# First output projection of a hybrid decoder step: its own schedule, four heads split early, conditioning tiles ahead, sample states last

### Which function is being tuned?

```python
def hgrn2_mixer(h, w_in, lb, norm_w, w_out, s0):
    ...
    o, s = gated_linear_recurrence(hd(jax.nn.silu(q), HG_KEY), hd(k.astype(h.dtype), HG_KEY),
                                   hd(i, HG_VAL), hd(log_f, HG_KEY), s0)
    o = head_rms_norm(o, norm_w.reshape(HG_HEADS, HG_VAL)).reshape(B, T, HG_DIM) * jax.nn.silu(g)
    return o @ w_out, s
...
    cs = jax.nn.silu(c)
    for l in range(DEPTH):
        mod = (cs @ w_ada[l] + b_ada[l])[:, None, :]
        sh1, sc1, g1, sh2, sc2, g2 = jnp.split(mod, 6, axis=-1)
        h = x * (1.0 + sc1) + sh1
        ...
        x = layer_norm(ALPHA * x + (1.0 + g1) * y, ln_w[l, 0], ln_b[l, 0])
        h = x * (1.0 + sc2) + sh2
        y = jnp.square(jax.nn.relu(h @ w_up[l])) @ w_down[l]
```

### Which lines change?

The first output projection gets a schedule of its own on each engine, and the second keeps the shared one. Heads 0 to 3 are split into two new buffers (`oh`, `ol`) at the end of the last pair's iteration, for which ScalarE and VectorE have that iteration outside the loop. All 32 conditioning tiles stand among the first five products and are turned at once ahead of the seventh product. The four sample-state matmuls come after it, one ahead of each of the next four products, and the first eight products alternate between the two first panels.

```diff
-HGO = Stage(HG, 1, 32, {1: 4, 2: 4, 3: 4, 4: 4, 9: 4, 14: 4, 19: 4, 24: 4}, emptied_by="V" * 8)
+HGO = Stage(HG, 1, 32, {0: 4, 1: 6, 2: 10, 3: 8, 4: 4}, emptied_by="V" * 8)
...
-OUT_ORDER = [(0, 0), (0, 1), (0, 2), (1, 0), (1, 1), (1, 2), (0, 3), (1, 3)] + [
+OUT_ORDER = [(0, 0), (1, 0), (0, 1), (1, 1), (0, 2), (1, 2), (0, 3), (1, 3)] + [
...
+    ol = mem.put("ol", [P, 4, T], F32R, at=act0)
...
TensorE:
+        def hg_last_state(x):
+            pn, (h, half_) = HG_PAIRS - 1, divmod(x, 2)
+            pe.wait_ge(H["s_masked"], 2 * pn + h + 1)
+            if x == 0:
+                pe.wait_ge(H["ps_read"], pn + 1)
+            elif x == 1:
+                pe.wait_ge(ada_copied, ADA_HGO)
+            elif x == 2:
+                pe.wait_ge(mod_ready, ADA_HGO)
+            else:
+                pe.wait_ge(H["ss_read"], 4 * pn + 1)
+            mm((b4, b5, b7, b4)[x][:, :], hg["ts"][:, 2 + h, :],
...
+        def hgo_fill(first, last):
+            if first == 0:
+                pe.wait_ge(H["level_read"], 9 * HG_PAIRS - 1)
+            for i in range(first, last):
+                ada(HGO, 0, i, i % KB, b5, 256 * (i // KB), i % KB == 0)
+        def hgo_product(s, between=None):
+            p, t = OUT_ORDER[s]
+            if s in (0, 2, 4, 6):
+                pe.wait_ge(a_ready, 4 * 1 + t + 1)
+            gemm(HGO, 0, s, p, t, *((hg["oh"], ol) if t == 0 else (a_hi, a_lo)), between=between)
+        def hg_out_projection():
+            pn = HG_PAIRS - 1
+            hg_level(pn, 6, False)
+            hgo_product(0, lambda: hg_level(pn, 7, False))
+            hgo_fill(0, 4)
+            hg_level(pn, 8, False)
+            hgo_product(1, lambda: [hgo_fill(4, 8), hg_turn(pn, 0), hg_sample_turn(pn)])
+            hgo_fill(8, 10)
+            hg_turn(pn, 1)
+            hg_read_out(pn)
+            hgo_product(2, lambda: [hgo_fill(10, 18), hg_out_head(pn, 0)])
+            hgo_fill(18, 20)
+            hg_sum(pn, 0)
+            hg_prompt_state(pn)
+            hgo_product(3, lambda: [hgo_fill(20, 24), hg_out_head(pn, 1)])
+            hgo_fill(24, 28)
+            hg_sum(pn, 1)
+            hgo_product(4, lambda: hgo_fill(28, 32))
+            hgo_product(5)
+            pe.wait_ge(H["o_read"], 2 * HG_PAIRS)
+            ada_turn(ADA_HGO, [b7[:, i * P:(i + 1) * P] for i in range(4)], hg["ada"])
+            hgo_product(6)
+            for x in range(4):
+                hg_last_state(x)
+                hgo_product(7 + x)
+            for s in range(11, 32):
+                hgo_product(s)
...
ScalarE:
+        def hg_iteration(n, last_n=False):
...
             level_exp(H, hg, n, 7)
+            if last_n:
+                act.wait_ge(H["o_ready"], 4)
+                F(hg["oh"][:, :, :], o_buf[:, 0:4, :], ACT.Copy).then_inc(a_high, 1)
             panel_done(HG, n, 15)
...
-        out_first(HGO)
-        out_projection(HGO, lambda s: hg_step(HG_PAIRS, s, False, True))
+        def hg_out_projection():
+            pn = HG_PAIRS - 1
+            level_exp(H, hg, pn, 8)
+            silu_exp(H, 2 * pn + 2, hg["g"][:, :, :])
+            act.wait_ge(tile_done, HGO.w0)
+            split_o(1)
+            cast(HGO, 0, 3)
+            key_exp(H, hg, pn)
+            act.wait_ge(H["o_ready"], 12)
+            split_o(2)
+            cast(HGO, 0, 4)
+            hg_turned(pn, 0)
+            hg_sample_turned(pn)
+            cast(HGO, 0, 5)
+            hg_turned(pn, 1)
+            hg_read_out(pn)
+            hg_out(pn, 0)
+            cast(HGO, 0, 6)
+            hg_rstd(pn, 0)
+            hg_out(pn, 1)
+            cast(HGO, 0, 7)
+            hg_rstd(pn, 1)
+            hg_prompt_state(pn)
+            act.wait_ge(H["o_ready"], 2 * HG_PAIRS)
+            split_o(3)
+            cast(HGO, 0, 8)
+            act.wait_ge(ada_used, HGO.ada_tile(0, 2 * KB))
+            act.wait_ge(ada_turned, ADA_HGO - 1)
+            F(hg["ada"][:, :], b5[:, :], ACT.Copy).then_inc(ada_copied, 1)
+            for s in range(6, 32):
+                cast(HGO, 0, s + AHEAD)
+                if s in (9, 11):
+                    hg_store(pn, (s - 9) // 2)
...
VectorE:
+            if last_n:
+                dve.wait_ge(a_high, 4 * 1 + 1)
+                V.tensor_tensor(ol[:, :, :], o_buf[:, 0:4, :], hg["oh"][:, :, :].bitcast(F32), ALU.subtract
+                                ).then_inc(a_ready, 1)
             silu_lin(H, 2 * n + 2, hg["g"][:, :, :], panel(HG, 3))
...
+        def hg_out_projection():
+            pn = HG_PAIRS - 1
+            hg_read(pn, 6, True)
+            level_mul(H, hg, pn, 8)
+            silu_mul(H, 2 * pn + 2, hg["g"][:, :, :], panel(HG, 3), HG, pn, 3)
+            hg_read(pn, 7, True)
+            low_part(1, 1, o_buf[:, 4:8, :])
+            split(HGO, 0, 3)
+            hg_read(pn, 8, True)
+            hg_key_mul(pn)
+            low_part(1, 2, o_buf[:, 8:12, :])
+            split(HGO, 0, 4)
+            hg_spread(pn)
+            hg_sample_split(pn)
+            split(HGO, 0, 5)
+            split(HGO, 0, 6)
+            hg_scale(pn, 0)
+            split(HGO, 0, 7)
+            hg_scale(pn, 1)
+            low_part(1, 3, o_buf[:, 12:16, :])
+            split(HGO, 0, 8)
+            hg_masked(pn)
+            mod_update(1, 0, 2, ADA_HGO, [b7[:, 0:256], b7[:, 256:512]])
+            for s in range(6, 32):
+                split(HGO, 0, s + AHEAD)
+                if s and s - 1 in OUT_DONE:
+                    p = OUT_DONE.index(s - 1)
+                    dve.wait_ge(tile_done, HGO.tile(0, s - 1) + 1)
+                    residual(HGO, 0, p, 0, 2, p)
+                if 7 <= s <= 10:
+                    hg_state(pn, s - 7, (b4, b5, b7, b4)[s - 7])
```

More of the change, by code:

```diff
@@ L175 @@
 MLP1 = Stage(GLO, 4, 64, emptied_by="A" * 8 + "V" * 8)
-ADA_HG, ADA_HGO, ADA_LN0, ADA_MLP0, ADA_LOW = 5, 13, 15, 16, 20
-OUT_ORDER = [(0, 0), (0, 1), (0, 2), (1, 0), (1, 1), (1, 2), (0, 3), (1, 3)] + [
+ADA_HG, ADA_HGO, ADA_LN0, ADA_MLP0, ADA_LOW = 5, 13, 14, 15, 19
+OUT_ORDER = [(0, 0), (1, 0), (0, 1), (1, 1), (0, 2), (1, 2), (0, 3), (1, 3)] + [
     (p, t) for p in range(2, 8) for t in range(4)]
@@ L264, in build_program @@
         ("hg.tm", [P, 2, 4, P]), ("hg.ts", [96, 4, P], F32R), ("hg.vsm", [96, 2, NB, P], F32R), ("hg.sq", [P, T]),
-        ("hg.s0", [P, 2, NB, P]), ("hg.sp", [P, 2, P]), ("hg.ada", [P, 256]),
+        ("hg.s0", [P, 2, NB, P]), ("hg.sp", [P, 2, P]), ("hg.ada", [P, 512]), ("hg.oh", [P, 4, T], F32R),
         ("hg.qz", [P, 2, 2, 4 * 36]), ("hg.os", [P, P]), ("hg.sel", [P, 2, NB // 2, 2, TB])])
@@ L769, in hg_prompt_state @@
             last.then_inc(H["ps_done"], 1)
+        def hg_last_state(x):
[10 more added lines that the diff above has]
+            mm((b4, b5, b7, b4)[x][:, :], hg["ts"][:, 2 + h, :],
+               hg["vsm"][:, h, 4 * half_:4 * half_ + 4, :].rearrange("p b v -> p (b v)"), start=True, stop=True
+               ).then_inc(H["ss_done"], 1)
         def hg_sample_state(pn, x, ada_count):
@@ L790, in hg_step @@
             if prev:
-                if s == 0 and not own:
-                    hg_level(pn, 6, False)
-                elif s == 1:
+                if s == 1:
                     hg_level(pn, 7, False)
@@ L834, in hg_iteration, with out_projection @@
                     hg_level(n, 0, True)
-        def out_projection(st, tail, event, after=None):
+        def hgo_fill(first, last):
[35 more added lines that the diff above has]
+                hgo_product(s)
+        def out_projection(st, tail, event):
             for s, (p, t) in enumerate(OUT_ORDER):
@@ L839, in out_projection @@
                     tail(2 * s)
-                if s < 3 or s == 6:
+                if s in (0, 2, 4, 6):
                     pe.wait_ge(a_ready, 4 * event + t + 1)
@@ L843, in out_projection @@
                     tail(x) for x in ((2 * s + 1,) if s < 5 else (11, 12) if s == 5 else ())])
[L844 to L861, removed]
         def layer_norm(i, event, filler=None):
@@ L915, in _ @@
             hg_iteration(n)
-        out_projection(HGO, lambda s: hg_step(HG_PAIRS, s, False, True), 1, hgo_ada)
+        hg_out_projection()
         layer_norm(0, 2, ln0_ada)
@@ L1295, in hg_ada_copy, with hg_turned, hg_sample_turned, hg_read_out @@
                 act.wait_ge(ada_turned, count - 1)
-            F(hg["ada"][:, :], bank[:, 0:256], ACT.Copy).then_inc(ada_copied, 1)
+            F(hg["ada"][:, 0:256], bank[:, 0:256], ACT.Copy).then_inc(ada_copied, 1)
+        def hg_turned(pn, h):
+            act.wait_ge(H["turned"], 2 * pn + h + 1)
+            F(hg["tm"][:, h].rearrange("p a c -> p (a c)"), b6[:, :], ACT.Copy).then_inc(H["turned_read"], 1)
+        def hg_sample_turned(pn):
+            act.wait_ge(H["s_turned"], pn + 1)
+            F(hg["ts"].rearrange("p a c -> p (a c)"), b7[0:96, :], ACT.Copy).then_inc(H["s_turned_read"], 1)
+        def hg_read_out(pn):
+            act.wait_ge(H["or_done"], pn + 1)
+            F(hg["os"][:, :], b4[:, 0:P], ACT.Copy).then_inc(H["or_read"], 1)
```

(123 more changed lines are left out.)

### What did one profiled run look like?

How to read it: one execution, slowest core, us unless ns; L and a number is a source line. 1 busy time by engine, 2 the same in 40 slices (tenths; PEclk the granted TensorE clock), 3 DMA queues, 4 the chain that set the end, 5 groups by cost and what they waited for, 6 DMA issues and landing times.

```text
span 3210.9 us, 66713 instructions
## 1 busy us (share of the span) xinstructions
PE 3072.6 (96%) x26916; PEld 2861.5 (89%) x26916; DVE 1722.1 (54%) x2402; ACT 1302.9 (41%) x1691; POOL 305.3 (10%) x306
## 2 busy tenths in 40 slices
PE   6899999989999999999999899999989999999998
PEld 3689898878799999999998788987979999999997
DVE  2377776664544444444445566665464454454444
ACT  1355555552433333333333544444354343343433
POOL 0022211110200000000001201110130000000001
PEclk8899999999999999999999999999989999999998
DMA  9998787867777577676776665665435555555551
GB/s 346 318 297 260 244 254 253 262 223 248 271 250 257 191 246 233 212 248 212 235 249 214 209 228 160 195 228 179 145 117 166 165 165 167 166 166 165 165 167 66
DMA packets 541631, 685.58 MB, mean 214 GB/s; under 512 B 22225, under 2 KB 469257, under 8 KB 541065
## 3 DMA queue, kind: packets, MB, share of 16 engines
q1 hardware_dynamic: 484402, 625.43, 59.8%
q10 hardware_dynamic: 56960, 56.21, 5.3%
HBM read 650.88 MB, written 30.67 MB: 212 GB/s over the span
## 4 chain that ended last, share of the span: by engine, by line
PE 87%; DVE 4%; DMA 4%; ACT 3%; issue 2%; POOL 0%; ACTq 0%; SPq 0%; DVEq 0%; POOLq 0%
PE main L521 26%; PE main L523 25%; PE main L522 25%; PE bank L531 4%; DMA raw<-in_w_ada 2%; DMA gl_s<-in_state_gla 1%; PE bank L655 1%; DVE z L2028 1%; DVE hg_s L1906 1%; DVE a_lo L1645 1%; DVE w_lo L1640 0%; PE bank L549 0%; ACT w_hi L1155 0%; ACT ln_h L1166 0%; PE bank L1037 0%
## 5 line engine op out<-in xcount | busy, mean ns | idle before, releaser
L1640 DVE TENSOR_TENSOR w_lo<-raw,w_hi 128x1024 fp32r<-128x1024 f32 x804 | 991.8, 1235 | 1246.4 <-ACT w_hi L1155 1242.3
L1155 ACT ACTIVATE w_hi<-raw 128x1024 fp32r<-128x1024 f32 x804 | 850.0, 1059 | 1570.9 <-PE main L523 1500.0
L521 PE MATMUL main<-a_hi,w_hi 128*128 128x288 f32 x4336 | 1318.9, 304 | 38.1 <-DVE a_lo L1645 32.1
L523 PE MATMUL main<-a_hi,w_lo 128*128 128x288 f32 x4336 | 1287.4, 297 | 0.0
L522 PE MATMUL main<-a_lo,w_hi 128*128 128x288 f32 x4336 | 1286.4, 297 | 0.0
L521 PEld LDWEIGHTS main<-a_hi,w_hi 128*128 128x128 f32 x4336 | 823.8, 190 | 79.8 <-issue 43.3
L522 PEld LDWEIGHTS main<-a_lo,w_hi 128*128 128x128 f32 x4336 | 823.3, 190 | 4.4 <-issue 1.7
L523 PEld LDWEIGHTS main<-a_hi,w_lo 128*128 128x128 f32 x4336 | 822.9, 190 | 0.0
L521 PE MATMUL main<-act_hi,w_hi 128*128 128x288 f32 x2048 | 605.9, 296 | 0.0
L523 PE MATMUL main<-act_hi,w_lo 128*128 128x288 f32 x2048 | 604.9, 295 | 0.0
L522 PE MATMUL main<-act_lo,w_hi 128*128 128x288 f32 x2048 | 601.9, 294 | 0.0
(11 more groups left out here) (284 smaller groups left out, 1862.6 us busy)
## 6 DMA issues: line engine op xcount, KB each, us to landing
raw<-in_w_ada SPq DMA_DIRECT2D x384, 512.0 KB, 6.5
raw<-in_w_up SPq DMA_DIRECT2D x256, 512.0 KB, 3.8
raw<-in_w_down SPq DMA_DIRECT2D x256, 512.0 KB, 3.6
raw<-in_hg_w_in SPq DMA_DIRECT2D x128, 512.0 KB, 6.4
raw<-in_gla_w_in SPq DMA_DIRECT2D x100, 512.0 KB, 3.8
raw<-in_hg_w_out SPq DMA_DIRECT2D x32, 512.0 KB, 5.6
gl_s<-in_state_gla ACTq DMA_DIRECT2D x32, 512.0 KB, 6.3
out_new_gla_sample<-gl_s ACTq DMA_DIRECT2D x32, 512.0 KB, 4.9
```

Source lines behind the costliest of these rows:

```text
L521: mm(out, hi, x_hi[:, kb, :], start=kb == 0, stop=False)
L523: last = mm(out, lo, x_hi[:, kb, :], start=False, stop=kb == KB - 1)
L1155: F(w_hi[:, st.split_slot(g)].rearrange("p k n -> p (k n)"), raw[:, slot, :], ACT.Copy).then_inc(hi_ready, 1)
L1640: V.tensor_tensor(w_lo[:, s].rearrange("p k n -> p (k n)"), raw[:, slot, :], w_hi[:, s].rearrange("p k n -> p (k n)").bitcast(F32), ALU.su ...
```

### How long did it take before?

| what | value |
|---|---|
| median of three runs | 3209.38 us |
| profiled execution, own time | 3212.64 us |
| profiled execution, span of the profile | 3210.9 us |
| TensorE busy | 3072.6 us (96%) |
| VectorE busy | 1722.1 us (54%) |
| ScalarE busy | 1302.9 us (41%) |
| GpSimd busy | 305.3 us (10%) |
| mean granted clock of TensorE | 0.976 |
| share of the chain that ended last: TensorE, VectorE, DMA, ScalarE | 87%, 4%, 4%, 3% |
| mean DMA rate over the span | 214 GB/s |

### What did the forecast say?

Around the first output projection, transfers and ScalarE's steps were to bound the start of the last-head product, TensorE the rest; 5.6 us behind it and 7 us ahead, about 12.5 us together, gave 3197 us, range 3186 to 3207.

### What happened to the run time?

About level: a run takes 0.26% less time than it did.

The kernel takes 3198.14 us after the change (median of 12 runs, 3193.92 to 3205.94) and 3207.97 us before it (12 runs on the same chip, 3203.25 to 3211.61). The ratio is 0.9974, with a 95% interval of 0.9965 to 0.9982: by the interval between 5.8 and 11.2 us less, by the two medians 9.8 us. The profiled execution took 3199.55 us, with a span of 3197.8 us.

A forecast was written before the change was run, and what follows sets the result against it.

The forecast's parts named there:

- TensorE limits the stage from the seventh product on: First output projection, behind the seventh product: TensorE is saturated; 88 us against 93.6 before, 5.6 us saved.
- The seventh product starts near 749 us, 7 us earlier: First output projection: last awaited weight tile lands near 740 us, ScalarE needs some 9 us more, then the last-head product starts.
- 24 tiles at 1.43 us: Transfers from about 702 us, ahead of the cast of product 7's weights: 0.524 MB each at 367 GB/s, 34 us together.
- The rival: ScalarE's in-order casts of weights five to seven wait behind conditioning tiles: product near 766 us, kernel about 3214 us; slower 0.07.

### Why the forecast of 3197 us held, and which of its steps did not

The kernel was forecast at 3197 us, faster, and takes 3198.14 us instead of 3207.97 us. The forecast added two savings: one behind the seventh product of the projection, the first product that needs the last heads, and one ahead of it. Only the first was there.

- *TensorE limits the stage from the seventh product on; 5.6 us are saved there.* The mechanism is right and the size too small: from the seventh product to the last residual the time fell from 93.6 to 85.4 us, 8.2 us. The forecast had priced 26 products at 3.23 us each, the slow clock at their start at 2 us and the four sample states at 2 us together, 88 us in all. In the trace a product takes 3.19 us (24 matmuls 0.133 us apart), the states take 0.23 to 0.24 us each, under 1 us together, and the slow start costs about 1.5 us.
- *The seventh product starts near 749 us, 7 us earlier.* This step failed. It starts at 756.39 us, against 756.33 us before. The forecast had the last awaited weight tile land near 740 us, after 24 tiles at 1.43 us and "a few" us for bursts, and the product 9 us later. The cast of that tile began at 749.75 us, and the product came 6.6 us later. Of the transfers two terms were off and nearly cancel: 29 tiles had to land, not 24, and while nothing stopped them they came at 399 GB/s, 1.31 us each, 38 us together, as long as the forecast had allowed. The term put at nothing is a stop of the transfers, and it made the tile late by about 9 us. It comes from a loop: ScalarE stood 12.27 us before the cast of the sixth product's weights, whose tile comes behind ten conditioning tiles; the small copies that TensorE needs stood behind that cast; TensorE waited 5.2 us for them with a full ring, and the transfers dropped to 127 GB/s for 8 us at a granted clock of 0.57, which is mostly the 1.2 GHz level. With only that cast moved behind the copies the hole is gone (395 GB/s), the cast of the last awaited tile begins at 741.48 us (9.4 us earlier, counted from the same exponential near 691 us in both traces) and the kernel takes 3194.32 us, 3.8 us less in medians.
- *The rival: three casts of weights wait 7 us each behind the conditioning tiles, the seventh product starts near 766 us, and the kernel takes about 3214 us.* The waits were there, longer than that (12.27, 12.99 and 5.56 us). But the kernel before had such waits as well. Between 690 and 756 us ScalarE's idle time ahead of its casts of weights that a transfer ended was 25.0 us before the change and 40.4 us after it, 15.4 us more. It did not make the kernel slower, since other parts of the same change had made room ahead of the seventh product, 18.1 us by the kernel with 16 tiles put back.

That the number came so close is in part luck. The failed step was worth 7.1 us; it was made up by 2.6 us more saved behind the seventh product, by 1.4 us by which the kernel before came out lower in 12 runs (3207.97 us) than in the first three (3209.38 us), and by about 1.7 us of the difference of the medians that the two traces do not show in this stretch.

The main cause of the measured outcome: 16 conditioning tiles, some 7 us of TensorE's work, left the stretch behind the seventh product, where TensorE is the limit, and their passage through the ring of buffers ahead of it took back all that the rest of the change had won there. So the change holds a gain of 17.6 us and gives 7.7 us of it back. With 16 of the 32 conditioning tiles put back behind the seventh product, and all else as changed, the kernel takes 3190.47 us, against 3208.09 us for the kernel before beside it. ScalarE's split of the last four heads, which the seventh product needs, then starts 43.9 us after ScalarE's last exponential of the last head pair's level 7 (near 691 us in each trace), instead of 62.0 us before the change and 62.5 us after it. In the traces the 16 tiles cost 18.7 us ahead of that split and save 7.3 us behind it; in medians they lose 7.7 us. It is partly their bytes: with a quarter of each conditioning tile transferred, which leaves TensorE's work as it is and gives it other data, the split comes 9.4 us earlier and the kernel takes 3189.82 us. It is partly the order on ScalarE, by which the small copies stood behind the cast of a far weight tile (3194.32 us with that cast moved); the two were not tried together, so how far they overlap is open.

Of the 17.6 us, the sample states behind the seventh product are worth 5.7 us (put back ahead, 16 tiles back too: 3196.19 us). When the first 16 tiles are done is worth nothing that was measured (as before the change: 3191.12 us). Splitting heads 0 to 11 late, in the full change, costs 4.9 us in medians and 1.3 us in the trace from that exponential to that split. The rest, about 7 us or more, was not isolated: it lies in the new order of casts, splits and the pair's steps on ScalarE and VectorE, or in the order of the first products, which changed in the second output projection too and can be worth up to about 2 us there (46.3 us before and 44.6 us after from its first split to that of the last heads).

The forecast's own sum, that the transfers hold the seventh product, should have led to the question what half of the tiles would do. By its own price of 1.43 us a tile, 16 tiles fewer take 23 us of transfers from ahead of that product, at a price of 16 x 0.465 = 7.4 us of TensorE's work behind it.

The page "DMA: Bandwidth & Descriptors" of the Trainium skill, section "Where 436 GB/s comes from", gives 435 GB/s as the ceiling of the memory ports and about 358 GB/s, half of what a stack gives its two cores, as what binds transfers between HBM and SBUF. With one core running, the trace stays below the first and above the second: 399 GB/s over 24 us after the change and 402 GB/s with the cast moved. At 358 GB/s, an estimate by that page, a tile of 0.524 MB would take 1.46 us, and by the measured 402 GB/s it takes 1.30 us; the forecast's 1.43 us lies between them, so the 7 us that were missed do not come from the price of a tile.

### What carries over to other kernels?

Moving work into an engine's idle time is free only if its data need not pass, in the same ring, ahead of data that a chain waits for; look at what then stands in the list ahead of the next awaited tile, and move only as much as lands in time. On an engine that goes in order, put the short steps for which others wait ahead of the step that waits for a far transfer, above all when those others are the ones that empty the ring. When a change has several parts and its sum comes out small, undo the parts one by one: here the best kernel that computes the same is the change with 16 of its 32 conditioning tiles put back (3190.47 us, against 3198.14 us for the whole change).

### What did the runs show of the hardware?

One core alone moved 399 to 402 GB/s over 24 us, with 512 KB tiles of 4 KB or 1 KB runs, and the kernel with the sixth product's cast moved kept 388 to 405 GB/s in the three windows of 10 us from 710 to 740 us. The median time of a load from issue to landing was 7.3 us for the conditioning tiles and 8.2 us for the weights between 690 and 770 us. Behind the wait of 5.2 us TensorE ran at a mean granted clock of 0.57 for 8 us, where the kernel with that wait away had 1.00 in the same 8 us; matmuls of 288 columns came 0.24 us apart there and 0.13 us apart from 734 us on, so 12 of them alone took 1.3 us longer.
